# A decoder layer with picked expert rows: the row gathers of all eight chunks as one stream from the first picks on

## The diff under test

All 2048 gathers become one stream, an object that lives across the stages from the first picks on and has its own ring (8 rows, 10 in the last stage), its own places in each engine's program and one count of rows. The stages after chunk 1's attention are now: picks of chunks 0 and 1, with the first 80 gathers after chunk 0's picks; attention of 2 and 3, with gathers up to 200; picks of 2 and 3, with gathers up to 440; attention of 4 to 7, up to 850; and the rest with the picks of 4 to 7. In attention a v row is split: TensorE adds its first half, VectorE its second ("split"); elsewhere TensorE adds it whole ("pe"). Picks, gates, normed tokens and residuals of each chunk are written to memory and read back when the stream comes to the chunk. A pick stage that is not the last loads the tables in halves of 2 MB through three buffers; the last keeps them whole. In a chunk's order 22 u rows now lead instead of 16. Attention keeps three bias tables instead of one and four, and takes the weights gained once from memory. The folding stage reads three weights that are transposed on the host, so its own transposes go. The diff, cut to its core:

```diff
+LEAD = 22
+ORDER = [("u", k) for k in range(LEAD)]
+for _k in range(PICKS - LEAD):
+    ORDER += [("u", LEAD + _k), ("v", _k)]
+ORDER += [("v", k) for k in range(PICKS - LEAD, PICKS)]
+GATHERS = len(ORDER)
...
+RING = 8
+WIDE_RING = 10
...
+        for n in range(CHUNKS * GATHERS):
+            s = next(i for i, (start, until, _) in enumerate(self.stages) if start <= n < until)
+            kind = ORDER[n % GATHERS][0]
+            pe += kind == "v"
+            dve += kind == "v" and self.stages[s][2] == "split"
+            self.stage_of.append(s)
+            self.pe_through.append(pe)
+            self.dve_through.append(dve)
+            if n == wide_from:
+                free = list(range(RING, WIDE_RING)) + free
+            slot = free.pop(0)
+            free.append(slot)
+            self.slot.append(slot)
+            self.before.append(last_in.get(slot))
+            last_in[slot] = n
...
+    def mode(self, n):
+        return self.stages[self.stage_of[n]][2]
+
+    def pe_columns(self, n):
+        return D if self.mode(n) == "pe" else BANK
...
+    def ahead(self, until):
+        c = until // GATHERS
+        end = until + RING if until >= GATHERS * c + LOAD_PICKS_AT + 1 else min(until + RING, GATHERS * (c + 1))
+        return min(end, CHUNKS * GATHERS)
...
+    def gpsimd(self, until):
+        pool = self.nc.gpsimd
+        for n in range(self.at["gpsimd"], until):
+            c, p = divmod(n, GATHERS)
+            kind, k = ORDER[p]
+            m = self.before[n]
+            if m is not None:
+                if ORDER[m % GATHERS][0] == "u":
+                    pool.wait_ge(self.u_used, PICKS * (m // GATHERS) + ORDER[m % GATHERS][1] + 1)
+                else:
+                    pool.wait_ge(self.v_pe, self.pe_through[m])
+                    if self.mode(m) == "split":
+                        pool.wait_ge(self.v_dve, self.dve_through[m])
+            if p == 0:
+                pool.wait_ge(self.picks_loaded, 32 * (c + 1))
+            pool.sem_inc(self.passed_pool, 1)
+            pool.indirect_dma_start(out=self.row(n), out_offset=None,
+                                    in_=self.io["peer_u"] if kind == "u" else self.io["peer_v"],
+                                    in_offset=bass.IndirectOffsetOnAxis(ap=self.expert[c % 2][:, k:k + 1], axis=0)
+                                    ).then_inc(self.row_loaded[self.slot[n]], 16)
...
+            if p == LOAD_PICKS_AT and c + 1 < CHUNKS:
+                act.wait_ge(self.picks_kept[c + 1], 32)
+                act.dma_start(self.expert[(c + 1) % 2][:, :], self.io["next_expert"][c + 1]).then_inc(self.picks_loaded, 16)
+                act.dma_start(self.gate[(c + 1) % 2][:, :, :], self.io["next_gate"][c + 1]).then_inc(self.picks_loaded, 16)
...
+            if kind == "v":
+                if k % TOPK == 0 or n - 2 < self.stages[self.stage_of[n]][0]:
+                    act.wait_ge(self.coeff_ready, PEER_HEADS * c + k // TOPK + 1)
+                made = self.pe_through[n]
+                need(act, self.v_pe, made - DIAGONALS)
+                act.activation(self.diagonal[:, made % DIAGONALS, :], self.ident[:, :], ACT.Copy,
+                               scale=self.coeff[:, k:k + 1]).then_inc(self.diagonal_ready, 1)
...
+    def vector(self, until):
+        dve = self.nc.vector
...
+                at = slice(TOPK * h, TOPK * (h + 1))
+                if h == 0:
+                    dve.wait_ge(self.picks_loaded, 32 * (c + 1))
+                dve.wait_ge(self.activated, PEER_HEADS * c + h + 1)
+                dve.tensor_tensor(self.coeff[:, at], self.active[:, at], self.gate[c % 2][:, h, :],
+                                  ALU.mult).then_inc(self.coeff_ready, 1)
+            row = self.row(n)
+            if kind == "u":
+                if k == 0:
+                    dve.wait_ge(self.x_loaded, 16 * (c + 1))
+                self.wait_row(dve, n)
+                dve.tensor_tensor_reduce(row, row, self.x[:, :], 1.0, 0.0, ALU.mult, ALU.add,
+                                         self.dots[:, k:k + 1]).then_inc(self.u_used, 1)
+            elif self.mode(n) == "split":
+                self.wait_row(dve, n)
+                dve.wait_ge(self.coeff_ready, PEER_HEADS * c + k // TOPK + 1)
+                self.wait_h(c, self.dve_through[n] - 1)
+                half = slice(BANK, D)
+                dve.scalar_tensor_tensor(self.h[:, half], row[:, half], self.coeff[:, k:k + 1], self.h[:, half], ALU.mult,
+                                         ALU.add).then_inc(self.v_dve, 1)
...
+    def tensor(self, until):
+        pe = self.nc.tensor
+        for n in range(self.at["tensor"], until):
+            c, p = divmod(n, GATHERS)
+            kind, k = ORDER[p]
+            if kind == "u":
+                continue
+            s = self.stage_of[n]
+            group = self.group(c, s)
+            if n == group[0] and c > 0 and self.group(c - 1, s):
+                pe.wait_ge(self.h3_ready, c)
+            made = self.pe_through[n]
+            pe.wait_ge(self.diagonal_ready, made)
+            self.wait_row(pe, n)
+            row = self.row(n)
+            for at in range(0, self.pe_columns(n), BANK):
+                last = pe.matmul(self.acc[:, at:at + BANK], self.diagonal[:, made % DIAGONALS, :], row[:, at:at + BANK],
+                                 start=(n == group[0]), stop=(n == group[-1]))
+            last.then_inc(self.v_pe, 1)
...
-        tasks += [("turn_q", 0), ("turn_q", 1)]
-        for h in range(MEM_HEADS):
-            if h + 1 < MEM_HEADS:
-                tasks += [("turn_q", 2 * h + 2), ("turn_q", 2 * h + 3)]
-            tasks += [("mem_scores", 2 * h), ("mem_scores", 2 * h + 1)]
-        tasks += [("turn_keys", 0), ("turn_keys", 1), ("turn_peer", 0)]
-        for i in range(PEER_TABLES):
-            if i + 1 < PEER_TABLES:
-                tasks += [("turn_peer", i + 1)]
-            tasks += [("peer_scores", i)]
-        by_dve = {"mem_t", "mem_scores", "peer_scores", "turn_keys"}
+        tasks += [("mem_scores", n) for n in range(2 * MEM_HEADS)]
+        tasks += [("peer_scores", i) for i in range(PEER_TABLES)]
+        by_dve = {"mem_t", "mem_scores", "peer_scores"}
...
-            sp.dma_start(w_q[:, :, :], io["w_mem_q"].rearrange("(t p) n -> p t n", p=P)).then_inc(q_loaded, 16)
-            sp.wait_ge(pair_filled, number[("mem_t", 1)] + 1)
-            sp.dma_start(keys, io["peer_sub_keys"].rearrange("i n d -> n i d")).then_inc(keys_loaded, 16)
+            sp.dma_start(w_q[:, :, :], io["w_mem_q_t"].rearrange("(t p) d -> p t d", p=P)).then_inc(q_loaded, 16)
+            sp.dma_start(keys_t[:, :, :], io["peer_keys_t"]).then_inc(keys_loaded, 16)
 
             sp.wait_ge(pair_filled, number[("v_t", 1)] + 1)
-            sp.dma_start(w_big[:, :, :], io["peer_w_q"].rearrange("(t p) n -> p t n", p=P)).then_inc(peer_loaded, 16)
+            for half in range(2):
+                at = slice(DT * half, DT * (half + 1))
...
+            TAIL = 8
+            rows_until = [start + int(c) for c in np.floor((until - TAIL - start) * np.cumsum(weights) / weights.sum())]
...
+                if stream is not None:
+                    stream.vector(rows_until[n])
...
+            if stream is not None:
+                stream.gpsimd(stream.ahead(until))
+                return
...
+                if stream is not None:
+                    stream.tensor(rows_until[n])
...
+def pick_chunks(nc, io, stream, chunks, events, until, resident):
...
+        HALF_SLOTS = 3
+        if resident:
+            stream.more_slots = sb("e_more_slots", [P, WIDE_RING - RING, D])
+            mem_scores = sb("e_mem_scores", [P, DT, D])
+            mem_values = sb("e_mem_values", [P, DT, D])
+            peer_scores = sb("e_peer_scores", [P, DT, 2 * D])
+            tables_loaded = [sem(f"e_tables_loaded{i}") for i in range(3)]
+        else:
+            halves = sb("e_halves", [P, HALF_SLOTS, DT, BANK])
+            half_loaded = [sem(f"e_half_loaded{i}") for i in range(HALF_SLOTS)]
...
+                elif name == "h2":
+                    sp.wait_ge(b.h2_ready, f + 1)
+                    sp.dma_start(io["next_h"][c], b.h[:, :]).then_inc(stream.x_kept[c], 16)
...
+                elif name == "x":
+                    sp.wait_ge(b.x_ready, f + 1)
+                    sp.dma_start(io["next_x"][c], b.rows[:, :]).then_inc(stream.x_kept[c], 16)
+                elif name == "live":
+                    sp.wait_ge(b.expert_ready, f + 1)
+                    sp.dma_start(io["next_expert"][c], b.best_at[:, :]).then_inc(stream.picks_kept[c], 16)
+                    sp.wait_ge(b.step, PICK_STEPS * (f + 1))
+                    sp.dma_start(io["next_gate"][c], b.gate[:, :, :]).then_inc(stream.picks_kept[c], 16)
...
+            for position, f, name in events:
+                stream.vector(position)
+                step(f, name)
...
+def first_two(until):
+
+    early = EARLY_STEPS.index
```

(147 more changed lines are left out.)

1120 lines of the change are left out of this document (465 added, 655 removed).

## The computation

```python
proj = rms_norm(h, norm_mix[l]) @ w_in[l]
c_q, c_kv, k_rope, dq, dk, dv = jnp.split(proj, [o1, o2, o3, o4, o5], axis=-1)
o_mla = mla_attention(c_q, c_kv, k_rope, ...)          # 8 heads, causal
o_dil = dilated_attention(dq, dk, dv)                  # 8 heads, three dilated windows
mixed = jnp.concatenate([rms_norm(o_mla, ...), rms_norm(o_dil, ...)], axis=-1)
h = h + mixed @ w_out[l]
h = h + memory_attention(rms_norm(h, ...), rms_norm(mem, ...), w_mem_q[l], w_mem_kv[l], w_mem_o[l])
h = h + peer_ffn(rms_norm(h, norm_ffn[l]), peer_w_q[l], peer_sub_keys[l], peer_u[l], peer_v[l])
return rms_norm(h, norm_final)
...
def chunk(xc):   # of peer_ffn: 128 tokens, 8 heads, 16 picks a head
s = jnp.einsum('chpd,hpnd->chpn', q, sub_keys)         # q = xc @ w_q; two halves of 128 keys
top_s, top_i = lax.top_k(s, K)
cand = top_s[:, :, 0, :, None] + top_s[:, :, 1, None, :]
best_s, best_j = lax.top_k(cand.reshape(C, Hh, K * K), K)
expert = ia * PEER_KEYS + ib
g = jax.nn.softmax(best_s, axis=-1)
a = jax.nn.gelu(jnp.einsum('cd,chkd->chk', xc, u_tab[expert]), approximate=False)
return jnp.einsum('chk,chkd->cd', g * a, v_tab[expert])
```

## The kernel as it stood

| what | value |
| --- | --- |
| median of three runs | 4195.86 us |
| profiled execution, its time | 4191.33 us |
| its span | 4189.5 us |
| PE / DVE / ACT / POOL busy, share of the span | 79% / 51% / 20% / 53% |
| gathers (software DMA queue), share of 16 engines' span | 67.9%, 1073.87 MB |
| other transfers (hardware DMA queue) | 11.8%, 177.66 MB |
| memory traffic | 299 GB/s over the span |
| granted TensorE clock, mean | 0.901 |

### Profiler output for the unedited kernel

One profiled execution on the slowest core, in us unless ns is written; L12 is line 12 of the kernel. 1 busy time (PEld: TensorE's weight loads), 2 busy tenths in 40 slices (PEclk: granted clock), 3 DMA queues, 4 the chain that ended last, 5 costly groups with the idle time before them and its releaser, 6 DMA issues.

```text
span 4189.5 us, 31321 instructions
## 1 busy us (share of the span) xinstructions
PE 3304.0 (79%) x9256; PEld 1623.6 (39%) x9256; DVE 2152.5 (51%) x4539; ACT 848.6 (20%) x1841; POOL 2230.4 (53%) x2068
## 2 busy tenths in 40 slices
PE   8779887846998982987797698779769877976777
PEld 6744444324566650432342243234224323422222
DVE  0321111374778743466556646655664665566443
ACT  1211112112334320211211221122122112111111
POOL 0000000004666524777777777777777777777775
PEclk9989996875779755999999899989989998998999
DMA  7510111817889839999999999999999999999998
GB/s 291 188 76 25 31 66 56 275 43 255 299 292 336 306 135 382 367 361 383 363 357 387 363 370 353 380 367 358 398 364 365 371 387 366 357 385 355 410 408 336
DMA packets 372270, 1253.40 MB, mean 299 GB/s; under 512 B 38160, under 2 KB 63632, under 8 KB 369680
## 3 DMA queue, kind: packets, MB, share of 16 engines
q0 software_dynamic: 294912, 1073.87, 67.9%
q1 hardware_dynamic: 77200, 177.66, 11.8%
HBM read 1219.80 MB, written 31.59 MB: 299 GB/s over the span
## 4 chain that ended last, share of the span: by engine, by line
PE 26%; DMA 21%; issue 8%; POOL 5%; DVE 2%; ACT 1%; POOLq 0%; SPq 0%; ACTq 0%; DVEq 0%
PE e_acc L1636 18%; DMA e_ring<-peer_v,e_expert_v 17%; PE e_product L1289 8%; POOL e_ring L1550 5%; DMA e_ring<-peer_u,e_expert_u 4%; DVE e_ring L1611 1%; ACT e_diagonal L1576 0%; ACT e_rows_t L1113 0%; PE e_turned L1275 0%; ACT e_rows L1118 0%; DVE e_place_f L1243 0%; DVE e_work L1240 0%; DVE e_work L1590 0%; DVE e_h_next L1183 0%; DVE e_mem_stat L1170 0%
## 5 line engine op out<-in xcount | busy, mean ns | idle before, releaser
L1636 PE MATMUL e_acc<-e_ring,e_diagonal 128*128 128x512 f32 x3584 | 1707.1, 610 | 591.7 <-ACT e_diagonal L1576 329.4
L1611 DVE CUSTOM_DVE_ANT_0 e_ring<-e_ring,e_x 128x1024 f32<-128x1024 f32 x896 | 1096.2, 1226 | 1043.6 <-DMA e_ring<-peer_u,e_expert_u 1041.7
L1636 PEld LDWEIGHTS e_acc<-e_ring,e_diagonal 128*128 128x128 f32 x3584 | 650.5, 192 | 1606.3 <-issue 1133.6
L1550 POOL DMA_INDIRECT e_ring<-peer_u,e_expert_u x896 | 941.4, 1051 | 388.2 <-issue 175.8
L1550 POOL DMA_INDIRECT e_ring<-peer_v,e_expert_v x896 | 949.7, 1060 | 363.6 <-issue 227.4
L1576 ACT ACTIVATE e_diagonal<-e_ident,e_coeff 128x128 f32<-128x128 f32 x896 | 327.3, 397 | 1034.7 <-PE e_acc L1636 859.5
L953 POOL TENSOR_SCALAR a_w_out<-a_w_out,a_gain_mix 128x1024 f32<-128x1024 f32 x16 | 17.5, 1113 | 966.0 <-DMA a_w_out<-w_out 966.0
L962 POOL DMA_INDIRECT a_rows<-peer_v,live_expert x128 | 164.8, 1287 | 128.5 <-DVE a_dots L908 71.4
L999 PEld LDWEIGHTS a_heads_out<-values,a_probs_t 128*128 128x128 f32 x1152 | 198.2, 258 | 87.6 <-ACT a_probs_t L831 51.4
L999 PE MATMUL a_heads_out<-values,a_probs_t 128*128 128x64 f32 x1152 | 212.0, 348 | 17.5 <-ACT a_probs_t L831 17.4
L962 POOL DMA_INDIRECT a_rows<-peer_u,live_expert x128 | 156.8, 1225 | 88.0 <-DVE live_h L914 40.9
(11 more groups left out here) (264 smaller groups left out, 2774.4 us busy)
## 6 DMA issues: line engine op xcount, KB each, us to landing
e_halves_first<-peer_scores SPq DMA_DIRECT2D x8, 2048.0 KB, 11.8
e_ring<-peer_u,e_expert_u POOLq DMA_INDIRECT x896, 6.6
e_ring<-peer_v,e_expert_v POOLq DMA_INDIRECT x896, 6.6
p_w_in<-w_in SPq DMA_DIRECT2D x8, 1104.0 KB, 14.1
f_w_big<-w_mem_kv SPq DMA_DIRECT2D x4, 2048.0 KB, 15.7
f_w_big<-peer_w_q SPq DMA_DIRECT2D x1, 8192.0 KB, 22.8
peer_scores<-f_stage_s SPq DMA_DIRECT2D x16, 512.0 KB, 3.5
a_w_out<-w_out SPq DMA_DIRECT2D x2, 4096.0 KB, 14.8
```

The lines of the kernel that those rows point to most:

```text
L1550: pool.indirect_dma_start(out=ring[:, n % RING, :], out_offset=None, in_=table, in_offset=bass.IndirectOffsetOnAxis(ap=expert[:, k:k + 1], ...
L1611: dve.tensor_tensor_reduce(row, row, live.x[:, :], 1.0, 0.0, ALU.mult, ALU.add, dots[:, k:k + 1]).then_inc(u_used, 1)
L1636: last = pe.matmul(acc[:, BANK * c:BANK * (c + 1)], diagonal[:, k % DIAGONALS, :], ring[:, (GATHERS * t + p) % RING, BANK * c:BANK * (c + ...
```

## On the chip

Run time went up by 2.5%.

The changed kernel takes 4292.49 us (median of ten runs, 4271.55 to 4319.45), the kernel before 4190.16 us beside it: a ratio of 1.0251, 95% interval 1.0216 to 1.0285, about 100 us slower. On another chip it took 4298.22 us against 4183.00, 1.0251 again (1.0180 to 1.0323). Ratios here leave out runs in the slow state (over 1.5% above the fastest of their kernel), so they can differ by some tenths of a per cent from those of the medians.

The account below looks back on a forecast made before the run. The prediction took the DMA engines to bound the gathers: 870 us to the first gather, 2930 for 2048 gathers, 210 for 79 MB beside them and 95 for early rows, attention and stage changes make 4105 us, between 3990 and 4235.

Parts of the forecast that it names:

- The first gather near 870 us: Start of the gather stream: 75 us from starting after the first chunk's picks and 25 us from folding-stage transposes removed.
- the 100 us that it took off: Before the first gather: 75 us for the earlier start, 25 us for transposes that leave the folding stage.
- 2048 gathers at 1.43 us each: Whole stream: 2930 us, at the pace of 1673 gathers in 2400 us between 1790 and 4190 us, DMA 98% busy.
- 79 MB beside them: Beside the stream: 16 table halves of 2 MB, 16 MB resident tables, some 28 MB attention tables and weights; 210 us.
- 95 us for the first 80 rows, attention and the changes of stage: Added for the first 80 rows sharing VectorE with the second chunk's top-16 steps, for attention, and for stage changes.
- two slow stretches of the kernel before: Attention, 2.06 us a gather with DMA at 0.88, and 1550 to 1650 us, where hardly a row is used.
- The strongest way to slower: In attention, 265 half rows load TensorE; 530 gathers at 2.06 us take 1090 instead of some 840 us; end near 4310.
- the clock rose as hoped: In attention, wide multiplications may lift TensorE's granted clock of 0.77; in the last stage they run at 0.97.

## Looking back

### Why the prediction was wrong

The forecast was 4105 us and faster; the kernel takes 4292 us and is 2.5% slower.

The main cause: the DMA engines already were 94% busy from the first gather on, and the change gives them more to carry there, while it starts the gathers only 79 us earlier and fills no idle time. Summed over windows of one trace of each kernel, 1194 MB follow the first gather instead of 1136, and the DMA engines are busy for 3177 us instead of 3010 (58 MB at 376 GB/s are 154 of these 167 us) and idle for 209 instead of 196. The largest part of the bytes is 33.5 MB of table halves for the picks of chunks 2 and 3, loaded beside the stream in a stage that begins with TensorE nearly full too (101 of the first 115 us).

The runs bear this out in part. On one chip the changed kernel took 4298.2 us; with 36.7 MB of the added transfers taken away and TensorE's products for the v rows of that stage cut to an eighth, 4225.1 us: 73 of 115 us came back. Of the table halves alone, 23.9 MB less gave some 30 us by the traces and as much new idle time, since TensorE stood right behind (the time itself, 4257.1 us on another chip, is not clear of the noise); with TensorE lightened as well, 36 us more on that chip. TensorE was not lightened with the whole halves left in, so no run says how the 73 us divide. And 33.5 MB of transfers added to the kernel before, with nothing else changed, cost 54 us (8 to 101).

Fewer bytes alone did not help: with the picks of chunks 2 and 3 made in the last stage again, 36 MB less followed the first gather, yet the kernel took 4292.2 us. The DMA engines were busy for 103 us less and idle for 90 us more, since attention of chunks 2 to 7 with 258 gathers then took 660 us, in which GpSimd waited 187 us for TensorE to free a buffer. In the kernel before, 256 gathers took 576 us there. Some 40 of the 115 us no run took away, and they are not put down to one part of the change.

Point by point:

- The first gather near 870 us: 905. The forecast counted from 970 us, where the kernel before has its first gather at 984; of the 100 us that it took off, 79 came.
- 2048 gathers at 1.43 us each and 79 MB beside them, 3140 us in all: the DMA engines are busy for 3177 us. The two are close only because 1.43 us was read from a stretch that held more than gathers: at a DMA share of 0.98 some 60 of the 2930 us are idle time, and about 16 MB of other transfers lie in that stretch. The bytes are the first step that failed. 120 MB lie beside the gathers; of the 41 MB that the sum does not name, some 14 MB are the handover of residuals and tokens through memory, the rest mainly residuals, gains and outputs that the kernel before moves as well.
- 95 us for the first 80 rows, attention and the changes of stage: this is the other step that failed. The DMA engines are idle for 209 us. The forecast took two slow stretches of the kernel before, attention and the gap before the last stage, for time that a continuous stream fills. For the DMA engines the gap was hardly one: they were idle for 16 of the 85 us from 1560 to 1645, and from 1600 to 1630, in which VectorE came to four rows, ran at a share of 0.89 to 1.07, loading 16.8 MB of tables that the changed kernel loads too. In attention they were idle for 120 us and are now for 96. The 40 us saved in these two places came back and 13 more: 12 us in the first 80 gathers, 20 in the picks of chunks 2 and 3, 21 more in the last stage. Among the marks of the idle time that is left are four changes of stage, at which the DMA share falls to 0.56 to 0.76 (33 us together), and output projections in attention, for which TensorE leaves the rows alone and GpSimd waits up to 19.6 us for one of 8 buffers.
- With 209 in the place of 95 the sum is 905 + 3177 + 209 = 4291 us, the span of the profiled run. Of the 186 us that the forecast was short, 35 are the start. As its terms stand, 37 are the bytes and 114 the idle time; with the 60 us inside the 1.43 counted as the idle time that they are, 97 are busy time and 54 idle time.
- The strongest way to slower, TensorE full in attention and 4310 us, came out near in time, which is partly luck. Its own figures, 1090 us for the 530 gathers there instead of some 840, would have made 4355 us. They took 965, about midway; the clock rose as hoped (0.77 to 0.84). Whether TensorE sets the pace there stayed open: cutting its half rows from 512 to 64 columns changed nothing (4297.2 us), but then its clock fell from 0.84 to 0.63 and it was busy nearly as long as before.

The Trainium skill, "DMA: Bandwidth & Descriptors", section "Issuing engines are not separate DMA queues", says that transfers begun by ScalarE, SyncE or GpSimd run on the same 16 DMA engines and interleave. The traces agree: gathers, loads of tables and the handover, from three engines, share one rate of 375 to 377 GB/s of busy time over the stream, whether the table halves or the handover are made smaller.

### What to carry to other kernels

Where DMA engines are 94% busy, put both versions through one account before a rearrangement: when the stream starts, how many bytes follow, how long the engines stay idle. A stretch in which no row is used is worth closing only as far as the DMA engines are idle in it (here 16 of 85 us), and only if the bytes of the new order do not fill it. A pace read from a busy stretch already holds that stretch's idle time and other bytes. A buffer that is reloaded beside a stream costs its bytes, not only the time for which its loads are waited for. When bytes are taken away, look at what stands behind: here TensorE did, and half of the gain turned into idle time.

### What the runs showed of the hardware

Narrower products need not free TensorE. In attention, 265 half rows, all but 8 of them cut from 512 to 64 columns, left its busy time at 558 instead of 576 us in the longer stage, because the granted clock (1 at the upper of its levels, 2.4 GHz, and 0.5 at the lower, 1.2 GHz) went from a mean of 0.84 to 0.63, and the other products took longer. In the stage of the picks the same cut, on rows of 1024 columns, lowered the clock from 0.94 to 0.71 and the busy time from 345 to 240 us.

The rate of the DMA engines was 375 to 377 GB/s of busy time over the whole stream in the kernel before, the changed one and six variants of it. By stretch it differs: 276 GB/s at a share of 0.78, about 354 of busy time, in attention of the kernel before; 409 at 1.03, about 397, where gathers alone run near the end of the changed one; and 462 at 1.07, about 432, over 10 us (1600 to 1610) in which the kernel before loads its tables.
